# Order of the input-projection stages in an 8-core hybrid attention/mLSTM block: mLSTM keys first

### Which function is being tuned?

```python
def reference(x, ...):                        # x (1, 512, 2048), all float32
    hproj = x @ w_in                          # 2048 x 11280
    na_qkv, ml_q, ml_k, ml_v, ml_o, ml_gates, merge_g = split(hproj, IN_SPLIT_POINTS)
    y_na = neighborhood_attention(q, k, v, na_rpb)       # 16 heads x 64, grid 8 x 64, window 8 x 16
    y_ml = mlstm_branch(ml_q, ml_k, ml_v, ml_o, ml_gates, ...)
    #   q, k = silu(dwconv3(q_pre, k_pre)); forward and backward mLSTM over all 512 tokens,
    #   4 heads x 256; head norm; * sigmoid(o_pre)
    g_na, g_ml = split(sigmoid(merge_g))
    mixed = g_na * (y_na @ w_branch_na) + g_ml * (y_ml @ w_branch_ml)
    x = layer_norm(ALPHA * x + mixed @ w_out)
    f = (gelu(dwconv3(x @ w_up_gate)) * (x @ w_up_val)) @ w_down    # 5504 wide
    return layer_norm(ALPHA * x + f)
```

### What does the change do?

The mLSTM keys become the first stage. Their weight tiles are cut by contraction (four 128-row blocks by 512 columns in each) instead of by output block, so x arrives in pieces beside the weights and 4 PSUM banks fill side by side. The order is then mLSTM queries, NA queries and keys, NA values, MLO, merge. mLSTM attention lies in the NA query, key and value tiles, NA attention in MLO and the merge gates. The gate products follow key tile 6. SBUF addresses, PSUM banks and slots follow: 6 raw slots from the start, 4 rounded ones from tile 12, 8 raw slots about MLO + 5. `K_CONV` spreads the conv and SiLU of the keys over tiles 4 to 12.

```diff
-T_NAV = 0
-T_NAK = T_NAV + 8
-T_MLQ = T_NAK + 16
-T_MLK = T_MLQ + 8
-T_MLO = T_MLK + 8
+T_MLK = 0
+T_MLQ = T_MLK + 8
+T_NAK = T_MLQ + 8
+T_NAV = T_NAK + 16
+T_MLO = T_NAV + 8
...
-NAK_TILES = [T_NAK + n for n in (0, 2, 4, 6, 8, 9, 10, 11)]
-NAQ_TILES = [T_NAK + n for n in (1, 3, 5, 7, 12, 13, 14, 15)]
-NA_AT = T_MLK + 2
-ML_AT = T_MLO + 1
-XT_STEP = 2
-ML_STEP = 8
+NAQ_TILES = [T_NAK + n for n in (0, 1, 2, 3, 8, 9, 10, 11)]
+NAK_TILES = [T_NAK + n for n in (4, 5, 6, 7, 12, 13, 14, 15)]
+NA_AT, NA_STEP = T_MLO + 1, 2
+ML_AT, ML_STEP = T_NAK + 3, 5
+K_CONV = (4, 4, 5, 5, 8, 9.5, 11, 12.5)
...
-RAW_SLOTS = [(0, 0, 0), (8, 0, 0), (16, 0, 0), (24, 0, 0), (72, T_MLO + 4, T_MLO), (80, T_MLO + 4, T_MLO),
-             (96, T_MLO + 4, T_MLO), (168, T_BNA, T_MLV), (152, T_BNA + 1, T_MLV), (160, T_BNA + 2, T_MLV, T_BNA + 2),
+RAW_SLOTS = [(0, 0, 0), (8, 0, 0), (16, 0, 0), (24, 0, 0), (178, 0, 0, 11), (186, 0, 0, 11), (72, 12, T_MLQ), (80, 12, T_MLQ),
+             (96, T_MLO + 4, T_MLO), (152, T_MLO + 5, T_MLO), (160, T_MLO + 6, T_MLO, T_BNA + 2), (168, T_BNA, T_MLV),
              (32, T_OUT + 2, T_BML + 1), (127, T_OUT + 4, T_BML + 1)]
-HI_SLOTS = [(48, 0, 0), (56, 0, 0), (64, 0, 0), (88, T_MLO + 3, T_MLO), (104, T_MLO + 4, T_MLO)]
+HI_SLOTS = [(48, 0, 0), (56, 0, 0), (64, 0, 0), (88, 12, T_MLQ), (104, T_MLO + 4, T_MLO)]
...
-    return min(n + (4 if n >= T_MLO else 2), IN_QUARTERS[2] - 1)
+    return min(n + (4 if n >= T_MLO else 3 if n >= 12 else 2), IN_QUARTERS[2] - 1)
...
-    return min(n + (3 if n >= T_MLO else 2), IN_QUARTERS[2] - 1)
+    return min(n + (3 if n >= 12 else 2), IN_QUARTERS[2] - 1)
...
@@ gpsimd queue @@
-            for n in range(8):
-                pool.wait_ge(s["w_used"], T_NAK - 2 + n)
-                pool.dma_start(xT_raw[:, 2 * n:2 * n + 2, :], xT_d[:, 2 * n:2 * n + 2, :]).then_inc(xT_in[n], 16)
...
+            pool.wait_ge(s["w_used"], T_MLQ)
+            for n in range(4):
+                pool.dma_start(xk_raw[:, 4 * n:4 * n + 4, :], xkey_d[:, 4 * n:4 * n + 4, :]).then_inc(xk_in[n], 16)
             pool.wait_ge(s["a_out"], 16)
-            pool.wait_ge(s["p_tr"], PAIRS)
+            pool.wait_ge(s["f_tr"], 1)
...
@@ scalar: order of the work @@
+                put(K_CONV[j], k_centre, j)
+                put(K_CONV[j], k_sigmoid, j)
+            put(7, gate_parts)
+            put(7.5, log1p_exp)
+            put(T_NAK + 1, q_conv, 0)
...
+            for i in range(PAIRS + 3):
+                if 0 <= i - 2 < PAIRS:
+                    put(NA_AT + NA_STEP * i, na_pT, i - 2)
+                if 0 <= i - 3 < PAIRS:
+                    put(NA_AT + NA_STEP * i, na_y, i - 3)
+                if i < PAIRS:
+                    put(NA_AT + NA_STEP * i, na_exp, i)
...
@@ tensor @@
+            def keys_of_all(n):
+                turn, k4 = divmod(n - T_MLK, 4)
+                hi_ready(n)
+                if turn == 0:
+                    pe.wait_ge(s["xT_lo_done"], 5 + k4)
+                for k in range(4):
+                    for f in range(4):
+                        o, w = ps[:, 4 * turn + f, :], part(whi, n, k, COLS, f * P, P)
+                        mm(o, w, xT_hi[:, 4 * k4 + k, :], start=turn == 1 and k4 == 0 and k == 0)
+                        mm(o, w, xT_lo[:, 4 * k4 + k, :])
+                    if k == 2:
+                        then(n - 0.5)
+                lo_ready(n)
+                for k in range(4):
+                    for f in range(4):
+                        last = mm(ps[:, 4 * turn + f, :], part(wlo, n, k, COLS, f * P, P), xT_hi[:, 4 * k4 + k, :], stop=k4 == 3 and k == 3)
+                last.then_inc(s["w_used"], 1)
...
-            put(T_MLK - 1, gates)
-            put(T_MLK - 1, q_transposes)
-            put(T_MLK - 1, gate_sum)
-            put(T_MLK + 1, f_transposes)
-            put(T_MLK + 1.5, f_tokens)
+            put(T_MLK + 6, gates)
+            put(T_MLK + 6.5, gate_sum)
+            put(T_MLQ, f_transposes)
+            put(T_MLQ + 2, f_tokens)
+            put(T_NAK, q_transposes)
...
-                put(ML_AT + ML_STEP * h + 2, ml_scores, h)
-                put(ML_AT + ML_STEP * h + 10, ml_transposes, h)
+                put(ML_AT + ML_STEP * h + 1, ml_scores, h)
+                put(ML_AT + ML_STEP * h + 5, ml_transposes, h)
```

More of the change, by code:

```diff
@@ L247, in build_program @@
         xT_lo = sb("xT_lo", [P, KB, S], 104, F32R)
-        xk_raw = sb("xk_raw", [P, KB, KEYS], 152)
-        xk_hi = sb("xk_hi", [P, KB, KEYS], 136, F32R)
-        xk_lo = sb("xk_lo", [P, KB, KEYS], 152, F32R)
+        xk_raw = sb("xk_raw", [P, KB, KEYS], 96)
+        xk_hi = sb("xk_hi", [P, KB, KEYS], 178, F32R)
+        xk_lo = sb("xk_lo", [P, KB, KEYS], 96, F32R)
         x80_hi = sb("x80_hi", [P, KB, T], 168, F32R)
@@ L253, in build_program @@
         x80_lo = sb("x80_lo", [P, KB, T], 173, F32R)
-        x96_hi = sb("x96_hi", [P, KB, T_Q], 136, F32R)
-        x96_raw = sb("x96_raw", [P, KB, T_Q], 198)
-        x96_lo = sb("x96_lo", [P, KB, T_Q], 142, F32R)
+        x96_hi = sb("x96_hi", [P, KB, T_Q], 194, F32R)
+        x96_raw = sb("x96_raw", [P, KB, T_Q], 200)
+        x96_lo = sb("x96_lo", [P, KB, T_Q], 200, F32R)
         wg_parts = sb("wg_parts", [P, KB, 8 * ML_H], 38, F32R)
[L259 to L264, removed]
-        nq_tok = sb("nq_tok", [T, W_BR], 32)
[L266 to L273, removed]
+        zeros = sb("zeros", [P, COLS], 150)
+        q_sig = sb("q_sig", [P, 8, T], 204.5)
+        q_cv = sb("q_cv", [P, 8, T], 124)
+        q_side = sb("q_side", [P, 4, T], 126.5)
+        qT = sb("qT", [P, 8, T], 202)
+        q_tok = sb("q_tok", [T_Q, W_BR], 128)
+        nq_tok = sb("nq_tok", [T, W_BR], 32)
+        nqT = sb("nqT", [P, 8, T], 124)
+        nkT = sb("nkT", [P, 8, KEYS], 194)
+        nv = sb("nv", [P, 2, W_BR], 128)
+        bias = [sb(f"bias{i}", [T, 2, KEYS], 136 + 2 * i) for i in range(4)]
+        sc = [sb(f"sc{i}", [T, 2, KEYS], 144 + 2 * i) for i in range(2)]
+        pT = [sb(f"pT{i}", [P, 4, T], (148, 149.25)[i]) for i in range(2)]
+        yna_hi = sb("yna_hi", [P, 8, T], 202, F32R)
+        yna_lo = sb("yna_lo", [P, 8, T], 204.5, F32R)
         li = sb("li", [ML_H, 2, S], 152)
@@ L327, in build_program @@
         raw_in = [sem(f"raw_in{i}") for i in range(len(RAW_SLOTS))]
-        xk_in = raw_in[4:4 + len(XK_PIECES)]
+        x_in = raw_in[6:6 + len(X_PIECES)]
         piece_in = [sem(f"piece_in{i}") for i in range(6)]
-        xT_in = [sem(f"xT_in{i}") for i in range(8)]
+        xk_in = [sem(f"xk_in{i}") for i in range(4)]
         bias_in = [sem(f"bias_in{i}") for i in range(4)]
@@ L364, in _, with x_piece @@
         def _(sp):
-            def x_keys(n):
-                first, count = XK_PIECES[n]
-                sp.dma_start(xk_raw[:, first:first + count, :], xkey_d[:, first:first + count, :]).then_inc(xk_in[n], 16)
+            def x_piece(n):
+                first, count = X_PIECES[n]
+                sp.dma_start(xT_raw[:, first:first + count, :], xT_d[:, first:first + count, :]).then_inc(x_in[n], 16)
             for n, (slot, _, free) in enumerate(RAW_PLAN):
                 if n in (2, 3):
-                    x_keys(4 + n)
+                    x_piece(4 + n)
                 if free:
                     sp.wait_ge(s["w_used"], free)
+                if n == next(m for m in range(NT) if RAW_SLOTS[RAW_PLAN[m][0]][0] in (152, 160)):
+                    sp.wait_ge(s["a_done"], ML_H)
                 if n in IN_QUARTERS:
@@ L418, in _ @@
             pool.wait_ge(s["qk_ps"], ML_H)
+            for pr in range(PAIRS):
+                if pr >= 4:
+                    pool.wait_ge(s["s_read"], pr - 3)
+                pool.dma_start(full(bias[pr % 4]).rearrange("t h k -> t (h k)"), bias_d[pr]).then_inc(bias_in[pr % 4], 16)
+            pool.wait_ge(s["pv_ps"], PAIRS)
             for k in range(KB):
@@ L433, in hi @@
                 (slot, before, _), (own, _, free) = RAW_PLAN[n], HI_PLAN[n]
-                act.wait_ge(raw_in[slot], 16 * (before + 1 + (raw_in[slot] in xk_in)))
+                act.wait_ge(raw_in[slot], 16 * (before + 1 + (raw_in[slot] in x_in)))
                 if free:
@@ L673, in _ @@
             put(4, gate_weights)
-            for n in range(8):
-                put(T_NAK + XT_STEP * n, xT, n)
             for c in range(2):
@@ L678, in _ @@
                 put(NAQ_TILES[4 * c + 3], nq_out, c)
-                put(NAQ_TILES[5 + c], x96, c)
+                put(5 + c, x96, c)
                 put(T_MLQ + 4 * c + 3, q_out, c)
+            for n in range(4):
+                put(11.5 + n, xk, n)
             for j in range(8):
                 put(NAK_TILES[j], nk_out, j)
[L683 to L704, removed]
+                put(K_CONV[j], k_centre, j)
+                put(K_CONV[j], k_sigmoid, j)
+            put(NAQ_TILES[7] + 1.5, nq_columns)
+            put(7, gate_parts)
+            put(7.5, log1p_exp)
+            put(T_NAK + 1, q_conv, 0)
+            put(T_NAK + 2, q_conv, 1)
+            put(T_NAK + 2.5, q_sigmoid)
```

(187 more changed lines are left out.)

95 lines of the change are left out of this document (33 added, 62 removed).

### What does the profiler show before the change?

The page is one execution under the profiler, slowest core; times in us unless marked ns, Lnnn a source line. Parts: engine busy times, 40 slices in busy tenths (PEclk is TensorE's granted clock), DMA queues, the critical chain, the costliest instruction groups (busy, mean ns, idle before and its releaser), DMA issues.

```text
span 960.9 us, 12530 instructions; the slowest of 8 cores (946.2 to 960.9 us)
## 1 busy us (share of the span) xinstructions
PE 859.6 (89%) x4107; PEld 602.7 (63%) x4107; DVE 741.5 (77%) x703; ACT 628.0 (65%) x595; POOL 30.4 (3%) x61
## 2 busy tenths in 40 slices
PE   7799999999998999799999968999887877878787
PEld 4688865777765555499756645766554544645564
DVE  3636676476568899687799869999887887877897
ACT  3544665436657788766666649878676666666685
POOL 0201000010000001010000000000000000000000
PEclk9899999999999999999999979999889999899898
DMA  8879789133279999999799999999999999999992
GB/s 214 277 246 324 257 294 312 47 123 108 71 221 336 325 336 343 343 335 337 236 321 332 349 348 337 324 342 343 338 337 343 340 328 346 341 337 332 332 369 75
DMA packets 44078, 278.65 MB, mean 290 GB/s; under 512 B 5420, under 2 KB 6508, under 8 KB 13344
## 3 DMA queue, kind: packets, MB, share of 16 engines
q1 hardware_dynamic: 39600, 263.73, 80.8%
q0 software_dynamic: 4416, 14.12, 4.8%
HBM read 277.26 MB, written 0.54 MB: 289 GB/s over the span
## 4 chain that ended last, share of the span: by engine, by line
PE 49%; DMA 34%; issue 6%; DVE 5%; ACT 5%; SPq 1%; ACTq 0%; DVEq 0%
PE ps L1200 48%; DMA raw<-w 34%; DVE wlo L782 3%; ACT whi L429 2%; PE ps L1203 2%; SPq L379 1%; ACT gate_s L429 0%; ACT wml L566 0%; SPq L367 0%; DVE st L1065 0%; DVE x1T L1026 0%; ACT yT L771 0%; ACT xs_hi L429 0%; DVE glu L1058 0%; ACT L566 0%
## 5 line engine op out<-in xcount | busy, mean ns | idle before, releaser
L782 DVE TENSOR_TENSOR wlo<-raw,whi 128x2048 fp32r<-128x2048 f32 (+2 forms) x263 | 565.7, 2173 | 129.7 <-ACT whi L429 128.3
L429 ACT ACTIVATE whi<-raw 128x2048 fp32r<-128x2048 f32 (+2 forms) x263 | 475.5, 1820 | 184.0 <-DMA raw<-w 164.3
L1200 PE MATMUL ps<-whi,x_hi 128*80 128x512 f32 (+1 forms) x224 | 90.2, 403 | 6.2 <-ACT whi L429 6.2
L1200 PE MATMUL ps<-whi,x_lo 128*80 128x512 f32 (+1 forms) x224 | 88.1, 393 | 0.0
L1200 PE MATMUL ps<-whi,x1T_hi 128*80 128x512 f32 (+1 forms) x176 | 70.0, 398 | 4.3 <-DVE x1T_lo L782 2.5
L1200 PE MATMUL ps<-wlo,x_hi 128*80 128x512 f32 (+1 forms) x224 | 62.4, 400 | 9.1 <-DVE wlo L782 9.0
L1200 PE MATMUL ps<-whi,x1T_lo 128*80 128x512 f32 (+1 forms) x176 | 69.6, 395 | 0.0
L1200 PE MATMUL ps<-wlo,hT 128*64 128x512 f32 x172 | 50.1, 409 | 13.1 <-DVE wlo L782 13.1
L1200 PE MATMUL ps<-wlo,x_own 128*64 128x512 f32 (+1 forms) x176 | 50.9, 413 | 6.3 <-DVE wlo L782 6.3
L1200 PE MATMUL ps<-whi,hT 128*128 128x512 f32 (+1 forms) x200 | 56.0, 403 | 0.0
L1200 PE MATMUL ps<-whi,x_own 128*128 128x512 f32 (+1 forms) x176 | 54.3, 435 | 0.0
(11 more groups left out here) (247 smaller groups left out, 1303.5 us busy)
## 6 DMA issues: line engine op xcount, KB each, us to landing
raw<-w SPq DMA_DIRECT2D x239, 1024.0 KB, 16.2
raw<-w SPq DMA_DIRECT2D x8, 768.0 KB, 23.1
raw<-w SPq DMA_DIRECT2D x16, 256.0 KB, 11.4
xT_raw<-xT POOLq DMA_DIRECT2D x8, 512.0 KB, 9.8
x_tok<-xtok POOLq DMA_DIRECT2D x16, 256.0 KB, 8.6
bias<-bias POOLq DMA_DIRECT2D x8, 160.0 KB, 3.4
wml<-a_dram POOLq DMA_DIRECT2D x4, 320.0 KB, 7.7
xk_raw<-xkey SPq DMA_DIRECT2D x2, 512.0 KB, 14.5
```

Of the source, the lines that this page charges most:

```text
L429: copy = lambda o, i, **kw: nc.scalar.activation(o, i, ACT.Copy, **kw)
L782: return tt(o, i, high.bitcast(F32), ALU.subtract)
L1200: return nc.tensor.matmul(o, a, b, start=start, stop=stop, skip_group_check=True)
```

### How long did it take before?

| | |
|---|---|
| time, median of 3 | 958.17 us |
| profiled execution, span of the slowest core | 960.9 us |
| spans of the 8 cores | 946.2 to 960.9 us |
| PE busy | 859.6 us (89%) |
| DVE busy | 741.5 us (77%) |
| ACT busy | 628.0 us (65%) |
| DMA | 278.65 MB, mean 290 GB/s |
| chain that ended last | PE 49%, DMA 34% |

### What was predicted before the run?

TensorE's work and gaps were taken to bound the stages before MLO, about 280 us. Terms -7 (work), -12 and -5 (gaps), -6 (slots), +5 (gate chain), +4 (NA attention) gave -21 us: 937 us, range 920 to 954.

### Did it help?

Slower: a run takes 3.3% more time than it did.

The changed kernel takes 989.8 us (median of 4 runs, 987.1 to 994.7), 1.033 times the kernel before (95% interval 1.030 to 1.037, against 958.38 us in the same comparison). The ratios leave out the runs in which one die ran at a lower granted clock than the other and over 1% longer, or which were over 1.5% above the fastest of their kernel, while the median times hold them. The profiled execution's slowest core, core 4, spans 987.7 us.

The account below looks back on a forecast made before the run.

Parts of the forecast that it names:

- The idea that TensorE bounds the stages ahead of MLO, with 7 us less work: Stages before MLO: TensorE's work and gaps set their 280 us; NA attention out, mLSTM attention in, is 7 us less.
- one or two short tiles to hide in, about 5 us: Gate chain (rows by DMA, exponential, scans): only one or two short tiles to hide in, a loss of about 5 us.
- 12 us back at the start, and about 5 more: Start: TensorE fed from the start except about 10 us, 12 us back; x out of later stages, about 5 more.
- 54 matmuls in 11.18 us: Key tile before the change: 54 plain matmuls take 11.18 us, 0.207 each, so 48 need 9.9 us.
- The figure for NA attention: Key tiles before the change: NA attention costs about 4 us a tile, 16 us in all, moved out of there.
- Two more tiles ready when MLO begins, 6 us: Start of MLO: six slots instead of four let two more tiles be ready, a gain of 6 us at 326 GB/s.
- Attention in MLO and merge does not quite fit, about 4 us: MLO and merge: NA attention's 16 us do not quite fit TensorE's 3 idle us in 30, losing about 4 us.
- The way to the slower side that the prediction named: MLO and merge: attention holds up rounding, 3 us per pair for 8; gates 10 us, no start gain: 965 us; slower 0.09.

### Why was the prediction wrong?

**The main cause.** The forecast was a gain of 21 us, to 937 us; the kernel lost 31 us, to 989.8. Some 20 of them are chains of small operations that had been hidden behind long tiles and were now placed beside short ones ahead of the output-gate tiles (MLO). TensorE stands idle for 37 us up to there, 12 us before; 15.3 us of it is one wait for the gate scans and 7.4 us one for the mLSTM queries. Placing the gate chain two key tiles earlier and the mLSTM attention three NA tiles later, its heads closer together, with nothing else changed, brought the end of that part from 289.6 to 272.8 us and the ratio from 1.033 to 1.011. With the neighbourhood attention pairs also three tiles apart instead of two the ratio was 1.0066; by the times this last step is within the noise, by the traces MLO and merge became 5 us shorter. What is left of the loss, 6.6 us by the times, lies by the traces in two places: tile 39 still ends at 273.0 us (268.0 before), with TensorE idle for 19 us against 12, and MLO and merge take 138.4 us (134.4 before). What causes these rests was not tested.

In the medians of the 8 cores the loss adds up so: 7 us less work for TensorE, 3 back in the first stage, 27 us more idle time in tiles 8 to 39 (15 for the scans, 7 for the queries, 4 in smaller gaps), 5 at half clock there, and 9 in MLO and merge, about 31 together.

**The idea that TensorE bounds the stages ahead of MLO, with 7 us less work,** held: the time up to tile 39 less idle time and half clock is 246.5 us, 253.8 before. Its other half, that the time must then fall, failed: gaps were only counted in the kernel before, and the new ones were guessed.

**The gate chain, "one or two short tiles to hide in, about 5 us".** This is the step that failed first: a term of 5 us that measured 15.3. The mechanism was seen and its size was not. From the gate sum to the end of the scans it takes 25 us (101.1 to 125.8), of which 8.5 us (111.6 to 120.1) are other work that stands between in the queues. Ahead of it lay a tile of 3 us, and the end of a key tile; TensorE waited 15.3 us. With the chain two key tiles earlier the wait was gone, tile 15 ended at 139.4 us instead of 149.9, and the kernel took 985.7 us, 1.024 times the one before (1.017 to 1.031). The length could have been read from the trace of the kernel before:

```profile
170.79 1.01 PE L1200 MATMUL ps<-g_parts,gfold_s 32*16 32x512 f32 x2 [0.17 <-ACT g_parts L429]
176.54 1.21 DVE L846 SCALAR_TENSOR_TENSOR ex<-fx 4x1024 f32<-4x1024 f32 x1 [3.89 <-DMA fx<-g]
184.82 1.06 ACT L521 ACTIVATE ex<-ex 4x1024 f32<-4x1024 f32 x1
188.02 2.33 DVE L855 TENSOR_TENSOR_SCAN fcum<-ex,fx 4x512 f32<-4x512 f32 x2
190.45 1.21 DVE L857 TENSOR_TENSOR li<-li,fcum 4x1024 f32<-4x1024 f32 x1
```

From 170.8 to 191.7 us it is 21 us, with TensorE in two key tiles meanwhile. Its own steps alone, a DMA wait of 3.9, three vector operations and two scans of 1.2 each, the exponential and logarithm of 1.05 each and, in the changed kernel, a table load of 1.28 us, make 13 us before anything stands between.

The Trainium skill, "TensorE: Matmul & The Clock Gate", section "Architectural detail: the array is 16× 32×32, not 1× 128×128", says that ScalarE and VectorE are strict FIFO. The trace agrees: the weights of tile 10 had landed at 72.3 us and their rounded slot came free with key tile 7 at 107.8 us, but ScalarE rounded them from 111.6 to 113.5 us, right behind the gates' exponential and logarithm.

**Left out of the sum: the query chain.** Query convolution, sigmoid and product ended at 182 us and the first mLSTM scores waited 7.4 us for them; NA tiles 16 to 23 took 52.0 us. With mLSTM attention four tiles later they took 42.7. That run as a whole was no faster (1.036), because its last head ended too late: the weight queue waited 15.4 us for it, and MLO took 43.7 us instead of 25.7. With the gates earlier, attention three tiles later and the heads four tiles apart MLO was back at 25.6 us.

**"12 us back at the start, and about 5 more".** The first stage gave back about 3 us, and of the 5 nothing came: apart from the two long waits, TensorE was idle for 9 us in tiles 8 to 39, 4 before. The piece "54 matmuls in 11.18 us" of the chain of waits, from 268.57 us on, was read as plain matmuls of a key tile with a spacing of 0.207 us. It is not: key tile 39 ends at 273.6 us on that core, so the piece runs on into the first MLO tiles, and the trace shows in it 47 matmuls of 512 columns and 8 short ones of 80 columns, which belong to NA attention. The timeline shows the spacing itself, in the kernel before:

```profile
184.33 0.39 PE L1200 MATMUL ps<-xT_lo,whi 128*128 128x512 f32 x1
184.56 0.39 PE L1200 MATMUL ps<-xT_hi,whi 128*128 128x512 f32 x1
184.78 0.39 PE L1200 MATMUL ps<-xT_lo,whi 128*128 128x512 f32 x1
```

It is 0.227 us, and the same in the changed kernel; 47 of them make 10.7 us. The 192 matmuls of the NA value stage need 43.6 us of 59.4, so 16 us were lost at the start before; the 416 of keys and gates need 94.4 of 107.0, so 13 are lost now. The figure for NA attention shrinks likewise: a key tile is 10.9 us plain and 14.3 with two pairs, 3.4 us each for four tiles, 14 us rather than 16.

**"Two more tiles ready when MLO begins, 6 us".** None of it came: MLO took 25.7 us in both kernels, by the ends of tiles 39 and 47. The fifth MLO tile takes a new slot that opens only when tile 39 is done, in both kernels, and the queue issues in order: it was issued at 274.1 us before and at 290.7 us after, in each case right behind tile 39. The two early slots do not let the queue pass that point; they let one more tile, the fourth of MLO, be issued ahead of it (at 279.8 us; before at 273.7, when tile 39 was done). This is read from the traces; no run tested it.

**"Attention in MLO and merge does not quite fit, about 4 us".** It was 9.1 us. A pair's steps stand in the queues between the roundings of weights. In the chain of waits of the changed kernel one pair reads:

```profile
319.90 0.69 DVE sc L878
320.68 0.69 DVE smax L880
321.72 1.28 ACT L539
323.43 0.68 ACT sc L539 x3
324.11 1.81 ACT whi L431
326.08 2.15 issue
329.02 0.69 DVE sc L878
```

A pair takes 9.1 us and there is one to every two tiles; DMA needs 6.3 us for two tiles of 1 MB at the 335 GB/s of the kernel before's merge tiles. The queues thus set a slower pace than the transfers while the eight pairs last (from tile 47 to 61 two tiles took 9.6 us, from there to tile 79, with weights waiting in the buffers, 5.6), TensorE gets its tiles in bursts, and its clock falls to the half level for 6.4 us' worth. Three tiles apart, and with the stages before it mended, MLO and merge took 138.4 us; the kernel before needs 134.4. The way to the slower side that the prediction named, rounding held up by attention and a gate chain of 10 us with no gain at the start, had the right parts and the wrong sizes: attention cost 9 us and not 24, the gates 15 and not 10, and the query chain is not in it. With the forecast's other terms its own terms add up to about 974 us, not 965, and either is below the 989.8 measured. The chance of 0.09 for slower was too low for a change that moved every chain.

### What carries over to other kernels?

When stages are reordered, add up the length of each chain of small operations from its rows, with what stands between its steps in the in-order queues, and set it beside the TensorE time of the tiles that will now lie under it. Here the gate chain, 21 us long, was free beside two key tiles of 11 us and more; at 25 us, beside the end of one key tile and one tile of 3 us, it cost 15. A chain that ends too late can also hold the transfers, through the buffer it keeps, so its end needs checking against the first load that reuses its memory, not only its beginning.

### What did the runs show of the hardware?

TensorE's clock fell to its lower level, 1.2 GHz, after gaps: in the changed kernel matmuls of 512 columns were spaced by 0.43 us from 126.8 to 131 us, behind the 15.3 us gap, and by 0.23 us from 131.6 us on. So this gap cost more than its length. Scattered gaps showed less of it: the kernel before was idle for 11 us in all in its MLO and merge tiles, and on five of its eight cores nothing was lost at the lower clock there, on the other three 0.9 to 1.7 us.

In the profile of the run with pairs three tiles apart and nothing else, the granted clock was 0.81 on all cores, on six of them for 161 us from 190 us on, on an otherwise unhindered TensorE, and tile 39 came 12 us late; the same instructions ran at 1.00 in the changed kernel's profile. The Trainium skill, "TensorE: Matmul & The Clock Gate", Part 1, section "Seeing it yourself", tells of a peak-current limiter that takes a die to 13/16 of its clock once three of its cores run dense matmuls. 13/16 is 0.8125, and the rows agree with that level; but with all 8 cores at work the profiles of the changed kernel and of four of its variants were without this level on every core, so the dense load alone did not bring it on. A single profile can therefore hide a gain or a loss of 1%, and stretches are best compared at the same clock.
